# Moving depthwise-convolution taps between the stages of a two-layer block

**Trace summary.** One profiled execution on the slowest core, in us unless ns is written; L12 is line 12 of the kernel. 1 busy time (PEld: TensorE's weight loads), 2 busy tenths in 40 slices (PEclk: granted clock), 3 DMA queues, 4 the chain that ended last, 5 costly groups with the idle time before them and its releaser, 6 DMA issues.

```text
span 3287.0 us, 40830 instructions
## 1 busy us (share of the span) xinstructions
PE 3036.0 (92%) x16475; PEld 2290.8 (70%) x16475; DVE 1740.0 (53%) x2911; ACT 1188.7 (36%) x1921; POOL 272.8 (8%) x146
## 2 busy tenths in 40 slices
PE   7988799999999979998999899989999899898998
PEld 3655554444444458876688665779988898897897
DVE  3258877451221277754447963239763544645554
ACT  4133320033232153332523023338655444444443
POOL 2000000000000000000000000000020243320342
PEclk8999999999999999999999999999999999998999
DMA  6222313422223322332222332245552465332562
GB/s 217 75 67 77 90 64 128 128 81 90 90 90 116 102 76 91 99 88 84 77 64 78 103 94 89 90 141 180 174 177 76 130 190 157 129 109 74 154 180 90
DMA packets 419327, 362.38 MB, mean 110 GB/s; under 512 B 20230, under 2 KB 392551, under 8 KB 419141
## 3 DMA queue, kind: packets, MB, share of 16 engines
q1 hardware_dynamic: 416928, 359.11, 35.4%
q10 hardware_dynamic: 1028, 0.39, 0.0%
q0 software_dynamic: 1184, 0.28, 0.0%
HBM read 358.70 MB, written 1.05 MB: 109 GB/s over the span
## 4 chain that ended last, share of the span: by engine, by line
PE 71%; DVE 17%; issue 5%; ACT 5%; DMA 2%; POOL 0%; SPq 0%; DVEq 0%; ACTq 0%
PE banks L1037 14%; PE banks L878 8%; PE banks L827 7%; DVE conv_out L2496 6%; PE banks L910 5%; PE banks L912 5%; PE banks L911 5%; PE banks L901 3%; ACT narrow_hi L1535 1%; PE banks L1000 1%; PE banks L1002 1%; PE banks L1001 1%; PE banks L1284 1%; PE banks L1068 1%; PE banks L1234 1%
## 5 line engine op out<-in xcount | busy, mean ns | idle before, releaser
L2286 DVE TENSOR_TENSOR narrow_lo<-wring,narrow_hi 128x1024 fp32r<-128x1024 f32 (+1 forms) x212 | 268.4, 1269 | 375.0 <-ACT narrow_hi L1535 374.8
L910 PE MATMUL banks<-operand_narrow,narrow_hi 128*128 128x256 f32 x1312 | 392.3, 299 | 50.5 <-DVE operand_narrow L2819 25.0
L1535 ACT ACTIVATE narrow_hi<-wring 128x1024 fp32r<-128x1024 f32 (+2 forms) x312 | 309.0, 999 | 222.1 <-PE banks L912 138.7
L911 PE MATMUL banks<-operand_narrow,narrow_hi 128*128 128x256 f32 x1312 | 376.2, 287 | 0.0
L912 PE MATMUL banks<-operand_narrow,narrow_lo 128*128 128x256 f32 x1312 | 376.2, 287 | 0.0
L797 POOL TENSOR_TENSOR narrow_lo<-wring,narrow_hi 128x1024 fp32r<-128x1024 f32 x100 | 250.3, 2505 | 1477.2 <-ACT narrow_hi L1535 1477.2
L910 PEld LDWEIGHTS banks<-operand_narrow,narrow_hi 128*128 128x128 f32 x1312 | 256.8, 196 | 61.7 <-issue 38.9
L2496 DVE SCALAR_TENSOR_TENSOR conv_out<-conv_in,vectors,conv_out 128x512 f32<-128x512 f32 (+1 forms) x464 | 286.8, 618 | 15.3
L1037 PE MATMUL banks<-operand_a,wring 128*128 128x512 f32 (+1 forms) x768 | 258.3, 491 | 7.0 <-DMA wring<-in_w_in_dram 3.9
L911 PEld LDWEIGHTS banks<-operand_narrow,narrow_hi 128*128 128x128 f32 x1312 | 257.1, 196 | 1.6
L912 PEld LDWEIGHTS banks<-operand_narrow,narrow_lo 128*128 128x128 f32 x1312 | 256.6, 196 | 0.0
(11 more groups left out here) (380 smaller groups left out, 5748.4 us busy)
## 6 DMA issues: line engine op xcount, KB each, us to landing
wring<-in_w_in_dram SPq DMA_DIRECT2D x52, 1024.0 KB, 5.3
wring<-in_w_ada_dram SPq DMA_DIRECT2D x48, 1024.0 KB, 5.4
wring<-in_ffn_wup_dram SPq DMA_DIRECT2D x44, 1024.0 KB, 5.1
wring<-in_w_ff_in_dram SPq DMA_DIRECT2D x32, 1024.0 KB, 5.4
wring<-in_w_ff_out_dram SPq DMA_DIRECT2D x32, 1024.0 KB, 5.8
wring<-in_ffn_wdown_dram SPq DMA_DIRECT2D x32, 704.0 KB, 4.7
wring<-in_w_in_dram SPq DMA_DIRECT2D x36, 512.0 KB, 4.7
wring<-in_w_in_dil_dram SPq DMA_DIRECT2D x18, 1024.0 KB, 5.0
```

Of the source, the lines that this page charges most:

```text
L910: pe.matmul(out, wh, a[:, 0:SEQ], start=first, stop=False)
L911: pe.matmul(out, wh, a[:, SEQ:512], start=False, stop=False)
L1535: act.activation(dst, src, f, **kw).then_inc(*inc)
L2286: tt(NL[:, v % 4, 0:kn, :], w, NH[:, v % 4, 0:kn, :].bitcast(F32), ALU.subtract).then_inc(ev("narrow_lo"), 1)
```

**Starting point.**

| what | value |
|---|---|
| time, median of 3 runs | 3290.93 us (3289.08 to 3292.8) |
| the profiled execution, time | 3288.82 us |
| the profiled execution, span | 3287.0 us |
| TensorE (PE) busy | 3036.0 us, 92% |
| VectorE (DVE) busy | 1740.0 us, 53% |
| all taps but each tile's first and last (L2496) | 286.8 us, x464 |

**Task.**

```python
def _conv_module(u, p):
    a, g = jnp.split(u, 2, axis=-1)
    h = a * jax.nn.sigmoid(g)
    h = _depthwise_conv(h, p['conv_dw'], p['conv_db'])   # 31 taps, 1024 channels
    h = jax.nn.silu(_layer_norm(h, p['conv_ln_g'], p['conv_ln_b']))
    return h @ p['conv_wo']

def _gla_out(o, r, p):
    ...
    y = _merge_heads(of).astype(r.dtype) * jax.nn.silu(r)
    return y @ p['gla_wo']

def _merge_branches(pt, ys, p):
    g_a, g_b, g_c = jnp.split(jax.nn.sigmoid(pt[10]), 3, axis=-1)
    return (g_a * ys[0] + g_b * ys[1] + g_c * ys[2]) @ p['w_out']
```

**Patch.** Three numbers are set per layer. Layer 0: taps in each GLA step four to three, behind each silu tile eight to six, at each iteration of the branch five to seven. Layer 1: six in each step as before, eight to five behind the silu tiles, eight to five in the branch. The `fill(2 * per_step)` behind the steps follows the first number.

```diff
-            per_step = 4 if l == 0 else 6
+            per_step, per_silu, per_branch = ((3, 6, 7), (6, 5, 5))[l]
...
-                fill(8)
+                fill(per_silu)
             wo = merge(f"wo{l}", n, True)
             for q in range(2 * KD):
                 if q % 4 >= 2:
                     next(wo)
                 if l == 0:
                     ada_slot(q % 2)
-                fill(5 if l == 0 else 8)
+                fill(per_branch)
             fill(TAPS * KD)
```

**Forecast.** The prediction took VectorE's queued taps to hold up layer 0's steps and silu stage and layer 1's silu tiles and branch, with VectorE's unchanged work limiting layer 1; 20 + 17 us took 3290.9 to 3254 us, range 3242 to 3272.

**After the run.** The edit saved 1.1% of the run time.

| | before | after |
|---|---|---|
| median of 4 runs each, us | 3291.41 (3289.08 to 3292.8) | 3254.44 (3252.95 to 3257.17) |
| ratio | | 0.989 (95% interval 0.9879 to 0.9902) |
| the profiled execution, time and span, us | 3288.82, 3287.0 | 3257.17, 3255.4 |
| TensorE busy, VectorE busy, us | 3036.0, 1740.0 | 3033.7, 1739.9 |

The kernel is 37 us faster, and both engines do the work that they did before. The profiled pair differs by less, 31.6 us: the profile of after fell on the slowest of its four runs. At the start of layer 1's output projection (`wout1`) the two traces stand 37.3 us apart (2175.61 and 2138.34 us), and the 5.7 us that are lost behind it lie in code that the change doesn't touch: from there to the end the trace of after takes 1117 us and that of before 1111, as do three of the four traces of the experiments (the fourth, 1109). No run shows why.

The account below looks back on a forecast made before the run.

Parts of the forecast that it names:

- Layer 0's GLA steps: Layer 0's steps: 26 lose one tap each, three in four counted as paying 0.78 us; 13 us kept of 15.
- Layer 0's silu tiles: Layer 0: fill after the steps loses two taps, 1.6 us; three silu tiles with two taps less bring TensorE forward 4.7 us.
- Layer 0's branch: Layer 0's branch: seven taps (5.5 us) an iteration stay under TensorE's about 7.1 us a tile, so they cost nothing.
- Layer 1: Layer 1's silu tiles and branch become TensorE's; branch ends about 21 us earlier, VectorE's 15.87 us idle is taken up: 17 us.
- The way to slower: TensorE's tiles already set steps and branch; 50 left-over taps delay ScalarE's squares and the latents about 10 us: 3301 us; slower 0.03.

**Why the prediction was right.**

The main cause: VectorE runs 248 convolution taps a layer between its other work, and where too many stood in a stage, TensorE waited for operands or for banks that VectorE had yet to read. The change moves taps to stretches in which VectorE idled while TensorE worked, and TensorE's waits shrink: 7.83 us to 1.53 among layer 0's silu tiles, 14.5 us to none from layer 1's fifth silu tile to the end of its output branch. With layer 0's numbers alone the kernel took 3265.07 us, 26 us less than before; layer 1's bring the other 11 or so, to 3254.44 (medians of two sessions, before at 3291.02 and 3291.41). VectorE's busy time stayed at 1740 us.

- *Layer 0's GLA steps, 13 us forecast: 16.1 in the trace; with the steps and the branch alone changed the kernel gained 17.7 us, the fill behind the steps included.* This term was mis-sized by a wrong reading. The forecast let one step in four pay nothing, because VectorE waits there 3.13 us for ScalarE's sigmoid, and took that wait to start from VectorE's product ahead of the taps, so that a tap less would only lengthen it. The wait is 3.13 us after the change too, and a round of four steps between two such waits took 27.84 us for 30.66, four taps less: the chain of waits leads through a difference that VectorE makes behind the taps and that ScalarE handles ahead of the sigmoid. So all 26 steps could pay, 26 x 0.78 = 20 us; 16 came, as in many of the later steps the chain had passed to TensorE's projection tiles. Two errors of opposite sign are in it: 5 us were left out for a wait that does not hold them back, and 2 us were taken off for TensorE where about 4 were due.
- *Layer 0's silu tiles, 1.6 + 4.7 = 6.3 us forecast: 8.86.* The gap of TensorE shrank by 7.83 - 1.53 = 6.3 us, exactly the forecast. What was left out is the clock behind the gap: two tiles and the product ahead of them took 15.72 + 1.89 us before and 14.00 + 1.06 after, 2.55 us, with a granted clock of 0.86 before and 1.00 after. The Trainium skill, "TensorE: Matmul & The Clock Gate", section "HAM oscillation — how this bites in real kernels", says of waits for a DMA that one that is long enough makes the next stretch of matmuls start cold; the two traces agree, though the wait here is for VectorE.
- *Layer 0's branch, free: 119.77 us before and after.* TensorE sets it, and VectorE had 49 us to spare in 119.
- *Layer 1, 17 us forecast: 15.5 in the trace of the mixer, about 11 in the whole kernel.* The forecast had the silu tiles and the branch become TensorE's, and the gain end at the idle time of VectorE behind them. The branch ended 20.3 us earlier (21 forecast), measured from the first silu tile, and the 50 taps left behind it took up the idle 15.87 us ahead of VectorE's read of the key projection; that read came 16.2 us earlier. TensorE lost about 1 us at the latents' sums of squares and 2.4 us in a longer wait ahead of the query projections (3.89 us for 1.53), and their matmuls ran 2.9 us longer at a lower clock; 1.3 us came back in the next stage. That VectorE's own work is the limit was shown by leaving 122 taps for the end, not 50: TensorE's branch ended no earlier, and the read came 35.3 us later. With the silu tiles alone relieved, and layer 0 as before, the gain was 9.9 us, and 10.0 in the mixer's trace: taps that queue in the branch hold TensorE's banks, for which it waited up to 2.23 us at a time, and the branch's number is worth 5.5 us there. In the whole time it is not shown to add anything (about 11 us against 9.9); the changed kernel's trace loses 5.7 us behind the mixer, in code that the change doesn't touch, for a reason that stays open.
- *The way to slower (TensorE already sets the steps and the branch, and the left-over taps delay ScalarE's squares)* was wrong of the steps, and of layer 1's branch at eight taps. Its second half is a real mechanism, and only its size was wrong: with 50 taps left over TensorE waited 0.60 us for ScalarE, with 122 it waited 36.01 us.

That the sum of 37 us was hit within half a microsecond is luck: layer 0's 20 us were 5 to 6 too low (25 in the trace, 26 in the whole time), and layer 1's 17 us too high by 1.5 in the trace and about 6 in the whole time.

The price of a tap came from the rows (0.78 us at 512 columns, 0.52 at 256). The Trainium skill, "VectorE: DVE Perf Modes", section "The TRN2 errata — SBUF-src ops pay a fixed extra latency per instruction", gives (N+151)/0.96 ns for a float32 `tensor_tensor` add: 691 ns at 512 elements and, as an estimate by that formula, 424 at 256; the trace agrees for the differences and products here (0.69 and 0.42 us), while a tap, a multiply-add, takes 0.75 and 0.48.

**What to carry to other kernels.**

Filler work in an in-order queue is costed by stage: compare what both engines need per tile, take taps out where the filler's engine is the longer and put them where it idles, and stop when both run without a gap. Taking out more only builds a tail: from 50 taps left over to 122, layer 1 lost 35 us of trace and won nothing ahead of it. For a wait inside such a loop, follow the chain to the instruction that starts it before deciding whether a shorter queue shortens it; one that looks like another engine's may begin behind one's own filler.

**What the runs showed of the hardware.**

A gap of TensorE can cost more than its length. Among layer 0's silu tiles, behind a gap of 7.83 us two tiles took 15.72 us, behind 6.25 us 16.06, behind 1.53 us 14.00; in layer 1 four tiles, 64 matmuls, took 13.98 us ahead of a gap of 4.13 us and 16.82 behind it. The length of one gap does not settle it: in the branch of layer 1, 32 matmuls behind 2.23 us took 8.83 us in the kernel before (7.07 without a gap), while behind 2.23 us in the kernel with the silu tiles alone relieved 16 took 3.69 (3.62 without). The granted clock in such stretches was a mean between the two levels, 1.2 and 2.4 GHz (0.86 of full speed in layer 0's late silu tiles, 0.87 behind the new wait of layer 1). So making a gap 6.3 us shorter was worth 8.86 us.
